# A decoder step on one core: double buffers for the retention's new state and head output, its stores issued before copied cache pieces, and auxiliary matmuls regrouped

## The edit

`o_ret` and `s_new` become two buffers each, used in turn, so that the waits for the previous head's norm and for the previous head's store become waits for the head before that. The store of a head's new state stands, in SyncE's order, ahead of the rolled pieces of the next quad instead of behind them, and waits for the store before it. The three parts of the last head's norm run in slots 1 to 3 of `qk` instead of 0 to 2. On TensorE the sums of squares (`pe_qk_ms`) move, in all slots but one, from the fourth to the second step of a slot, behind the state's output (`pe_state_o`), and the turns of the value tiles (`v_tile`) from the sixth to the second. The diff in full:

```diff
--- before.py
+++ after.py
@@ -219,11 +219,11 @@
         sig = at("sig", 68928, [2, T])
         a_dec = at("a_dec", 71040, [3 * P])
         k_dec = at("k_dec", 72576, [2, RQ])
-        o_ret = at("o_ret", 74624, [4, S])
+        o_ret = [at(f"o_ret{i}", a, [4, S]) for i, a in enumerate((74624, 58368))]
         o_sq = at("o_sq", 78720, [4, S])
         o_sum = at("o_sum", 82816, [S])
         o_rms = at("o_rms", 83840, [S])
-        s_new = at("s_new", 104064, [2, RV])
+        s_new = [at(f"s_new{i}", a, [2, RV]) for i, a in enumerate((104064, 85248))]
 
         state = [at(f"state{i}", a, [2 * RV]) for i, a in enumerate((0, 4096, 8192, 12288, 104064, 66816, 70912, 75008))]
         qk = at("qk", 41472, [2 * AT, T])
@@ -751,10 +751,10 @@
 
         def act_ret_o(act, h):
             act.wait_ge(o_psum, h + 1)
-            if h:
-                act.wait_ge(ob_done, h)
+            if h >= 2:
+                act.wait_ge(ob_done, h - 1)
             src = aux67[:].rearrange("p c (e f) -> p (c e) f", e=2)
-            nc.scalar.activation(o_ret[:], src, ACT.Copy)
+            nc.scalar.activation(o_ret[h % 2][:], src, ACT.Copy)
             nc.scalar.activation(o_sq[:], src, ACT.Square).then_inc(osq_done, 1)
 
         def dve_ret_sum(dve, h):
@@ -781,12 +781,12 @@
                 nc.vector.reciprocal(o_rms[:], o_rms[:]).then_inc(orinv_done, 1)
             if part == 1:
                 dve.wait_ge(orinv_done, h + 1)
-                nc.vector.tensor_tensor(o_ret[:], o_ret[:], o_rms[:].unsqueeze(1).to_broadcast([P, 4, S]),
+                nc.vector.tensor_tensor(o_ret[h % 2][:], o_ret[h % 2][:], o_rms[:].unsqueeze(1).to_broadcast([P, 4, S]),
                                         ALU.mult).then_inc(on_done, 1)
             if part == 2:
                 dve.wait_ge(on_done, h + 1)
                 dve.wait_ge(out_of["dve"], ph.out0 + 4 * h + 4)
-                nc.vector.tensor_tensor(ob[:, 4 * h:4 * h + 4, 0:S], ob[:, 4 * h:4 * h + 4, 0:S], o_ret[:],
+                nc.vector.tensor_tensor(ob[:, 4 * h:4 * h + 4, 0:S], ob[:, 4 * h:4 * h + 4, 0:S], o_ret[h % 2][:],
                                         ALU.mult).then_inc(ob_done, 1)
 
         def pe_ret_state(pe, h):
@@ -801,10 +801,10 @@
 
         def act_ret_state(act, h):
             act.wait_ge(snew_psum, h + 1)
-            if h:
-                act.wait_ge(ret_stored, 16 * h)
+            if h >= 2:
+                act.wait_ge(ret_stored, 16 * (h - 1))
             for p in range(2):
-                nc.scalar.activation(s_new[:, p], aux67[:, p], ACT.Copy).then_inc(snew_out, 1)
+                nc.scalar.activation(s_new[h % 2][:, p], aux67[:, p], ACT.Copy).then_inc(snew_out, 1)
 
         def act_gr_tile(act, ph, t):
             act.wait_ge(pe_half, 4 * ph.q0 + t + 1)
@@ -1371,19 +1371,21 @@
                         roll(sp, done)
                         done += 1
 
+            def ret_store(sp, h):
+                if h:
+                    sp.wait_ge(ret_stored, 16 * h)
+                sp.wait_ge(snew_out, 2 * h + 2)
+                sp.dma_start(ret_out[h].rearrange("(p r) e -> p (r e)", r=2),
+                             s_new[h % 2][:].rearrange("p r e -> p (r e)")).then_inc(ret_stored, 16)
+
             for q in range(p_qr.q0, p_gr.q0 + p_gr.quads):
                 for j in range(0, 4, 2):
                     sp.wait_ge(pe_half, 4 * q + j)
+                    if j == 0 and q >= p_gr.q0 + 1:
+                        ret_store(sp, q - p_gr.q0 - 1)
                     if q < p_qk.q0 - 1:
                         roll_more(sp, 2 if KIND_OF[q] == "gr" else j // 2 + q % 2 * (1 - j // 2))
-                if q >= p_gr.q0 + 1:
-                    h = q - p_gr.q0 - 1
-                    sp.wait_ge(snew_out, 2 * h + 2)
-                    sp.dma_start(ret_out[h].rearrange("(p r) e -> p (r e)", r=2),
-                                 s_new[:].rearrange("p r e -> p (r e)")).then_inc(ret_stored, 16)
-            sp.wait_ge(snew_out, 2 * RH)
-            sp.dma_start(ret_out[RH - 1].rearrange("(p r) e -> p (r e)", r=2),
-                         s_new[:].rearrange("p r e -> p (r e)")).then_inc(ret_stored, 16)
+            ret_store(sp, RH - 1)
 
             for n in range(4):
                 sp_state_load(sp, n)
@@ -1718,8 +1720,8 @@
 
             for t in range(2 * AT):
                 qk_slot(t, p_qk.q0 + t // 4, t % 4)
-                if t < 3:
-                    dve_ret_norm(dve, p_gr, RH - 1, t)
+                if 1 <= t < 4:
+                    dve_ret_norm(dve, p_gr, RH - 1, t - 1)
             for t in range(AT):
                 qk_slot(2 * AT + t, p_v.q0 + t // 4, t % 4)
                 if t == AT - 1:
@@ -1901,7 +1903,7 @@
                 if 2 <= s <= B * RH + 1:
                     steps[1].append(lambda: pe_state_o(pe, (s - 2) // 4, (s - 2) % 4))
                 if 2 <= s < 2 * AT + 2:
-                    steps[6 if s == AT + 2 else 3].append(lambda: pe_qk_ms(pe, s - 2))
+                    steps[6 if s == AT + 2 else 1].append(lambda: pe_qk_ms(pe, s - 2))
                 if s == 2 * AT + 1:
                     steps[5].append(lambda: pe_qk_samples(pe))
                 if s in SPREAD_AT:
@@ -1940,7 +1942,7 @@
             for t in range(AT):
                 steps = slot_steps(RH * p_qk.quads + t)
                 if t in V_TURNED:
-                    steps[5].append(lambda: v_tile(V_TURNED[t]))
+                    steps[1].append(lambda: v_tile(V_TURNED[t]))
                 if t == AT - 1:
                     steps[1].append(lambda: pe_state_turn(pe))
                 pe_wide_half(pe, p_v, t // 4, t % 4, between=steps)
```

## The computation

```python
def _rms_plain(x):
    xf = x.astype(jnp.float32)
    return xf * lax.rsqrt(jnp.mean(xf * xf, axis=-1, keepdims=True) + EPS)

def _retention(q, k, v, s0, chunk):
    ...
    def step(state, qkv):
        qc, kc, vc = qkv
        a = jnp.einsum('bihd,bjhd->bhij', qc, kc) * dmat[None]
        o = (jnp.einsum('bhij,bjhe->bihe', a, vc)
             + jnp.einsum('bihd,bhde->bihe', qc, state) * q_dec[None, :, :, None])
        state = state * s_dec[None, :, None, None] + jnp.einsum('bjhd,bjhe->bhde', kc * k_dec[None, :, :, None], vc)
        return state, o
    s_fin, o = lax.scan(step, s0.astype(jnp.float32), (blocks(q), blocks(k), blocks(v)))

# in _block: a step over the sample tokens uses state_ret as s0, the prompt uses zeros
    orr, s_new = _retention(qr, kr, vr, s0, chunk)
    ob = _rms_plain(orr).reshape(B, T, R_V_W) * jax.nn.silu(gr.astype(jnp.float32))
    ...
    qa = (_partial_rope(_rmsnorm(qa.reshape(ha), a_q_norm), pos) * A_SCALE).reshape(g5)
    ka = _partial_rope(_rmsnorm(ka.reshape(ha), a_k_norm), pos).reshape(g5)
```

## Baseline

| what | value |
|---|---|
| median of 3 runs | 966.3 us (964.16 to 967.69) |
| the profiled execution, own time | 965.82 us |
| its span in the profile | 963.8 us |
| busy shares | PE 97%, PEld 91%, DVE 63%, ACT 51%, POOL 23% |
| chain that ended last | PE 74%; DVE 11%; ACT 6%; DMA 4%; issue 4% |
| state load, 512 KB, issue to landing | 7.8 us median |
| `acc<-xh,wh` matmul (L408), mean | 285 ns |

### Profiler output for the unedited kernel

How to read it: one execution, slowest core, us unless ns; L and a number is a source line. 1 busy time by engine, 2 the same in 40 slices (tenths; PEclk the granted TensorE clock), 3 DMA queues, 4 the chain that set the end, 5 groups by cost and what they waited for, 6 DMA issues and landing times.

```text
span 963.8 us, 19287 instructions
## 1 busy us (share of the span) xinstructions
PE 931.0 (97%) x7863; PEld 879.4 (91%) x7863; DVE 609.3 (63%) x851; ACT 488.9 (51%) x752; POOL 218.1 (23%) x233
## 2 busy tenths in 40 slices
PE   9999999999999988899999999889999999999998
PEld 8999999999999877788888999669899999999998
DVE  6666655579955555677787744336566866666443
ACT  6444434455545544656655555326675744444332
POOL 0343330026500000167673104000001033333100
PEclk9999999999999999999999999989999999999999
DMA  9998779999988884899998787736878978897792
GB/s 358 384 339 303 263 255 341 339 387 341 333 283 280 305 284 175 292 354 354 330 339 296 257 297 249 239 119 230 316 247 299 327 249 310 316 306 236 264 366 103
DMA packets 62568, 281.15 MB, mean 292 GB/s; under 512 B 8177, under 2 KB 9329, under 8 KB 60881
## 3 DMA queue, kind: packets, MB, share of 16 engines
q10 hardware_dynamic: 39024, 131.61, 41.2%
q1 hardware_dynamic: 23456, 148.31, 40.6%
HBM read 256.64 MB, written 111.32 MB: 382 GB/s over the span
## 4 chain that ended last, share of the span: by engine, by line
PE 74%; DVE 11%; ACT 6%; DMA 4%; issue 4%; ACTq 0%; SPq 0%; POOL 0%; DVEq 0%
PE acc L408 14%; PE acc L410 13%; PE acc L409 13%; PE att L408 7%; PE att L409 7%; PE att L410 7%; DVE wl L388 3%; ACT wh L382 3%; DMA raw<-w 2%; PE aux L983 1%; PE aux L798 1%; DMA ret_out<-s_new 1%; PE att L842 1%; DVE state L974 1%; PE aux L1089 1%
## 5 line engine op out<-in xcount | busy, mean ns | idle before, releaser
L388 DVE TENSOR_TENSOR wl<-raw,wh 128x1024 fp32r<-128x1024 f32 (+2 forms) x280 | 334.5, 1197 | 237.3 <-ACT wh L382 231.9
L382 ACT ACTIVATE wh<-raw 128x1024 fp32r<-128x1024 f32 (+2 forms) x280 | 277.4, 994 | 217.0 <-PE acc L410 147.3
L408 PE MATMUL acc<-hh,wh 128*128 128x264 f32 x432 | 130.9, 303 | 0.1
L409 PE MATMUL acc<-hl,wh 128*128 128x264 f32 x432 | 122.8, 284 | 0.0
L410 PE MATMUL acc<-hh,wl 128*128 128x264 f32 x432 | 122.8, 284 | 0.0
L408 PE MATMUL acc<-xh,wh 128*128 128x264 f32 x416 | 118.7, 285 | 1.1 <-DVE wl L388 1.1
L408 PE MATMUL att<-xh,wh 128*128 128x264 f32 x416 | 118.5, 285 | 0.1
L409 PE MATMUL att<-xl,wh 128*128 128x264 f32 x416 | 117.9, 283 | 0.0
L409 PE MATMUL acc<-xl,wh 128*128 128x264 f32 x416 | 117.9, 283 | 0.0
L410 PE MATMUL att<-xh,wl 128*128 128x264 f32 x416 | 117.8, 283 | 0.0
L410 PE MATMUL acc<-xh,wl 128*128 128x264 f32 x416 | 117.8, 283 | 0.0
(11 more groups left out here) (255 smaller groups left out, 1998.8 us busy)
## 6 DMA issues: line engine op xcount, KB each, us to landing
raw<-w ACTq DMA_DIRECT2D x207, 512.0 KB, 5.9
state<-state_in SPq DMA_DIRECT2D x32, 512.0 KB, 7.8
state_out<-state SPq DMA_DIRECT2D x32, 512.0 KB, 6.1
raw<-w ACTq DMA_DIRECT2D x32, 384.0 KB, 6.1
kv<-cache SPq DMA_DIRECT2D x48, 256.0 KB, 4.4
raw<-w ACTq DMA_DIRECT2D x32, 320.0 KB, 6.0
raw<-w SPq DMA_DIRECT2D x9, 512.0 KB, 9.3
kv_out<-cache SPq DMA_DIRECT2D x3, 960.0 KB, 5.3
```

Source lines behind the costliest of these rows:

```text
L382: nc.scalar.activation(wh[n % HI_RING][:, 0:slot_size(n)], raw[n % RAW_RING][:, 0:slot_size(n)], ACT.Copy).then_inc(hi_done, 1)
L388: nc.vector.tensor_tensor(wl[n % RAW_RING][:, 0:slot_size(n)], raw[n % RAW_RING][:, 0:slot_size(n)], wh[n % HI_RING][:, 0:slot_size(n)].bi ...
L408: nc.tensor.matmul(out, w_hi, xh, start=first, stop=False)
L409: nc.tensor.matmul(out, w_hi, xl, start=False, stop=False)
```

## Timing with the edit

Change in run time: -1.1%.

| | before | after |
|---|---|---|
| median | 966.37 us (964.16 to 967.82, 8 runs) | 954.76 us (951.97 to 960.42, 8 runs) |
| span of the profiled execution | 963.8 us | 952.3 us |

The ratio is 0.9886, 95% interval 0.9861 to 0.991: the kernel after is about 1.1% faster. The medians differ by 11.6 us and the spans of the two traces by 11.5 us, so the traces can account for the gain.

A forecast was written before the change was run, and what follows sets the result against it. It took TensorE to set the pace, with gaps left by a chain through ScalarE. Gains of 5 + 1 + 2 + 1 = 9 us gave 957.3 us; 1 us off for late loads made it 958.3 us, range 952.5 to 964.5.

The forecast's parts named there:

- the root lies behind the store wait: Retention phase: the norm's root follows the store wait in ScalarE's order, and TensorE's next head waits for it; ScalarE's store waits total 13.0 us.
- The term that was too small: Other quads of the retention phase, beside the windows around the store waits: 1 us expected back.
- the 5 us around the store waits: Retention phase, two windows around the store waits: 5 us expected back of 6.9 us of TensorE idle and slow clock.
- the lower granted clock behind a stop: Retention phase, first store-wait window: TensorE drops to its lower level right behind a gap, clock 0.91, costing 1.6 us.
- moving the last head's reciprocal out of the first slot: Phase qk, with 5.8 us of idle TensorE in 109 us: taking the reciprocal out of its first slot gives 2 us.
- The regrouped matmuls: TensorE's 24 sums: slower restarts saved, 4.4 us at most, counted as 1 us because the records overlap.
- The later state loads: Loads of states 5 to 7 leave about 4.4 us later, landing just when ScalarE wants state 5; 1 us taken off.
- its way to a slower kernel: Late loads hold ScalarE 4 us at each of three states, eating the 9 us: 970 us; chance of slower 0.09.
- the retention term: Retention phase: 5 us around the store waits and 1 us from the other quads.

## Looking back

### Why the prediction was right in its path and its range, and wrong in the size of its terms

**The main cause.** The change made the kernel 11.6 us faster (966.37 to 954.76 us), and 10.4 us of it lie in the retention phase: from the copy of head 0's new state to that of head 3 it takes 59.6 us instead of 70.0. The larger part is one wait. ScalarE runs in program order, and it stood twice, 13.0 us in all, for the store of the previous head's new state, because it had one buffer for that state and SyncE issued each of these stores behind paced cache pieces, 14 us after the copy. The root that TensorE's next head needs came behind that wait. In the timelines of ScalarE and TensorE before, put in one order, TensorE goes on 0.11 us after the end of each root:

```profile
348.90 0.47 ACT L775 ACTIVATE o_rms<-att,tab 128x256 f32<-128x256 f32 x1
349.48 0.63 PE L712 MATMUL att<-tab,kr 128*128 128x128 f32 x4 [2.13 <-issue]
...
374.02 0.47 ACT L775 ACTIVATE o_rms<-att,tab 128x256 f32<-128x256 f32 x1
374.60 0.63 PE L712 MATMUL att<-tab,kr 128*128 128x128 f32 x4 [2.28 <-issue]
```

With the stores alone issued ahead of the pieces, and every buffer single, both stops were gone, the phase took 63.1 us, 6.9 less than before, and the kernel 959.84 us instead of 965.48. The prediction said that TensorE stands because the root lies behind the store wait, and it was right in that path. It saw 6.9 us of idle and slow clock in the two windows around these waits (0.9 of it is the stop for the squares, below) and counted 5, with no reason for leaving out the rest; the store wait alone was worth 6.9.

**The term that was too small: the output buffer.** Beside the 5 us around the store waits the prediction gave 1 us to the rest of the phase. With the store waits gone, the second buffer of the head output was worth 3.5 us: heads followed each other after 21.0 us with one buffer and 19.9 with two. With one, ScalarE stood 5.5 us in each of three heads for the previous head's norm, its squares came late, and TensorE stood 0.94 us for them; its eight state matmuls behind the stop took 3.67 us instead of 3.59. The three stops are in the trace of the kernel before (total us, times, longest us of TensorE's waits), and they alone exceed the 1 us:

```profile
PE aux L798 <- ACT o_sq L758: 2.8, 3, 0.9
```

**The two waits are not additive.** Alone, the output buffer brought nothing (968.18 us beside 965.48, ratio 1.0017, 0.9999 to 1.0034), since ScalarE then stood 19.2 us for the stores instead of 13.0. In the retention phase the order alone gave 6.9 us, the output buffer alone took 1.3, and both gave 10.4. The prediction counted 5 and 1, 6 us in all, and missed 4.4 us: 1.9 of the store wait and 2.5 of the output buffer. The trace after shows that all of it was to be had: in the window of 340 to 360 us TensorE is busy for 20.00 of 20.00 us.

**The clock.** The prediction counted the lower granted clock behind a stop as part of the cost. That holds: after, it is 1.00 throughout the phase, and with the output buffer alone, where the first stop grew to 3.7 us, the granted clock behind it was 0.50, the matmuls there were 0.21 us apart instead of 0.12, and the clock of the whole phase was 0.93. But the prediction had the clock fall behind a gap as a rule, and before the change it fell only behind the first of the two stops above, not behind the second, longer one. The Trainium skill ("TensorE: Matmul & The Clock Gate", What's actually happening) has the clock at one of two levels, 1.2 or 2.4 GHz, by how busy TensorE was of late; the granted clocks of 0.50 and 1.00 and the two spacings agree with the two levels.

**The start of the next phase.** The prediction counted 2 us for moving the last head's reciprocal out of the first slot. The stretch from the last state copy to the first read of a sample state fell by 1.1 us from before to after (12.4 to 11.3). With the retention part of the change alone, the norm in its old slots and the matmuls in their old places, it was 13.1 us, and with only the matmuls in their old places it was 11.3 us, so the slots are worth 1.7 us there. About 1.1 us of that is TensorE's stop ahead of the first state's update, 2.5 us with the old slots and 1.3 with the new; the other 0.6 is the clock, for behind the same stop of 2.5 us it was 0.50 with the retention part alone and 1.00 before the change. So the step was right in kind, and the gain from before to after was 1.1 us for the 2 counted. Over the whole phase of 109 us TensorE's idle time fell only from 5.8 to 5.4 us.

**The regrouped matmuls: 1 us expected, none found.** The prediction hoped that sums of squares directly behind the state's output would save a restart of TensorE, by a matmul record of 0.47 instead of 0.285 us. Those records overlap, and only distances between starts count. Timeline of TensorE before, around the state's output:

```profile
440.31 0.28 PE L410 MATMUL att<-hh,wl 128*128 128x264 f32 x1
440.52 0.62 PE L983 MATMUL aux<-state,q_own 128*8 128x128 f32 x16
441.07 0.39 PE L408 MATMUL att<-hh,wh 128*128 128x264 f32 x1
441.30 0.28 PE L409 MATMUL att<-hl,wh 128*128 128x264 f32 x1
...
441.79 0.29 PE L410 MATMUL att<-hh,wl 128*128 128x264 f32 x1
441.91 0.60 PE L842 MATMUL att<-qk_sq,tab 128*128 128x256 f32 x2
...
442.47 0.28 PE L409 MATMUL att<-hl,wh 128*128 128x264 f32 x1
```

and after, with both in one place:

```profile
433.13 0.28 PE L410 MATMUL att<-hh,wl 128*128 128x264 f32 x1
433.34 0.62 PE L983 MATMUL aux<-state,q_own 128*8 128x128 f32 x16
433.89 0.70 PE L842 MATMUL att<-qk_sq,tab 128*128 128x256 f32 x2
434.24 0.47 PE L408 MATMUL att<-hh,wh 128*128 128x264 f32 x1
434.55 0.28 PE L409 MATMUL att<-hl,wh 128*128 128x264 f32 x1
```

From L410 to the next L409 it is 0.24 us without anything between. Before, the two insertions cost (0.99 - 0.24) + (0.68 - 0.24) = 1.19 us; after, the one costs 1.42 - 0.24 = 1.18 us. The record behind the sums is still 0.47 us: in this slot the two cost the same side by side as apart, and no restart was saved. With only the regrouping undone the kernel took 954.13 us, beside 954.76 for the full change; an effect under 1 us would not show in these runs.

**The later state loads: 1 us feared, none lost.** The prediction took 1 us off, and put its way to a slower kernel, on the loads of states 5 to 7: issued a slot later, they would land too late and hold ScalarE. Timelines of SyncE and ScalarE after:

```profile
404.13 1.29 SPq L940 DMA_DIRECT2D state<-state_in  x3
...
411.82 1.15 ACT L965 ACTIVATE state<-state,tab 128x1024 f32<-128x1024 f32 x1
```

The loads leave 24.2 us behind the last copy of `s_new` instead of 20.3, so they are 3.9 us later within the phase, and ScalarE takes state 5 only 7.7 us after the first of them is issued (12.0 before). No wait of ScalarE for a state load is in the trace from 380 to 560 us. So the margin did shrink as forecast, but it was not used up, and with it the way to a slower kernel was closed.

**The sum.** By the traces 10.4 us in the retention phase and 1.1 at the start of the next make the 11.5 us of the spans. The prediction had 6, 2, 1 and -1, which is 8 us and 958.3; the measured 954.76 lies in its range of 952.5 to 964.5. The time came out too high because the retention term was undersized by 4.4 us, while two terms came in 1.9 us short together and the feared 1 us was not lost: 8 + 4.4 - 1.9 + 1 = 11.5. No term had its measured size; that the sum missed by 3.5 us and not by more is in part luck, as the two terms that were too large covered 1.9 us of the one that was too small.

**Order or buffer.** For the store wait either would have done. With the stores put back behind the pieces and two state buffers the retention phase took the same 59.6 us (956.87 us in all, ratio 0.9909, 0.9877 to 0.9942), and with the stores ahead and one state buffer too (954.17 us). The Trainium skill ("DMA: Bandwidth & Descriptors", Rules for kernel authors) advises to issue a DMA early and to wait on its semaphore late. The runs agree, and show that one of the two is enough here: issued ahead, a store landed in 4.5 us in the median (5.0 with the full change) and no one waited for it; issued behind, it landed in 8.0 us, and with a second buffer no one waited either.

### What to carry to other kernels

Look for an engine that runs in order and waits for a store of a buffer that it wants to fill again, then look when the store was issued: if it stood behind paced transfers in the issuing engine's order, moving its issue costs no memory, and here it was worth as much as a second buffer. When an engine has two waits in a row, price them together: here taking away one alone moved its time to the other, while taking away both gave more than the sum. Measure what an inserted group of matmuls costs by the distance of starts around it, not by the durations of overlapping records.

### What the runs showed of the hardware

A stop of TensorE did not always bring the lower clock. In the kernel before, TensorE's two longest waits ahead of a head's transposes were 2.1 and 2.3 us; behind the first the granted clock was 0.59 in 352 to 354 us, while over 366 to 391 us, which holds the second, it was 1.00. So the price of nearly equal stops differed by about 1.6 us within one execution. A stop of the same 2.46 us, ahead of the first state's update, shows it across kernels. TensorE's matmul right behind it, before the change and with the retention part alone:

```profile
402.66 0.47 PE L959 MATMUL aux<-vr_hl,picked 128*128 128x512 f32 x1 [2.46 <-DVE state L974]
...
393.73 0.76 PE L959 MATMUL aux<-vr_hl,picked 128*128 128x512 f32 x1 [2.46 <-DVE state L974]
```

The granted clock behind it was 1.00 before (402.6 to 406.6 us) and 0.50 with the retention part alone (393.7 to 397.0 us). What decides between the two no run here shows, so a gap's cost is best read from the granted clock behind it.
